# Where a hybrid decoder kernel loads its token rows, and who adds the squares of its latents

## The edit

Token rows 2 to 5 (and two later ones) are loaded behind later units, and are squared later. ScalarE squares two latent chunks before it splits the fourth latent-query unit, the other two after. GpSimd adds the four chunks' squares; TensorE then sums one column per tile of the result, 4 tiles for the keys' latents and 2 for the queries'. The mean of the token rows moves behind the first latent-query chunk on VectorE.

```diff
-SQUARES_AFTER = {13: 2, 17: 2, 21: 2, 26: 1, 27: 1, 31: 1, 32: 1, 35: 1, 37: 1}
+SQUARES_AFTER = {13: 2, 19: 2, 23: 2, 27: 1, 28: 1, 31: 1, 32: 1, 35: 1, 37: 1}
 SQUARED_AT_KEY = {15: 2}
-SQUARED_AT_CQ = {1: 6}
-SQUARED_AT_GATE = {0: 8, 2: 10, 4: 12}
+SQUARED_AT_CQ = {0: 4, 3: 6}
+SQUARED_AT_GATE = {1: 8, 3: 10, 5: 12}
...
+            def added(squares, signal):
+
+                for c in range(1, KL):
+                    pool.wait_ge(signal, c + 1)
+                    ins = nc.gpsimd.tensor_tensor(squares[:, 0, :], squares[:, 0, :], squares[:, c, :], ALU.add)
+                    if c < KL - 1:
+                        link(ins)
+                ins.then_inc(signal, 1)
+
+            added(sq_c, s_sqc)
             factors(F_X, P, 2)
+            added(cq_sq, s_cqsq)
...
             splits(unit("cq", 3))
-            input_squares(4)
-            splits(unit("cq", KL))
...
-            for j in range(KL):
-                latents_high(j)
+            latents_high(0)
+            latents_high(1)
+            splits(unit("cq", KL))
+            latents_high(2)
+            latents_high(3)
             rotary_halves()
...
-                dve.wait_ge(s_sum, KL + 1)
+                dve.wait_ge(s_sum, 2)
...
-                dve.wait_ge(s_sum, KL)
+                dve.wait_ge(s_sum, 1)
...
-            input_mean()
             for j in range(KL):
                 latents_low(j)
...
                 if j:
                     latent_queries_low(j - 1)
+                if j == 0:
+                    input_mean()
                 if j == 1:
                     latent_mean()
...
-            def token_sums(dst, squares):
-
-                for t in range(2):
-                    for c, v in enumerate(squares):
-                        mm = nc.tensor.matmul(dst[:, t:t + 1], v[:, t * OWN:t * OWN + P], ones[:, 0:1],
-                                              start=c == 0, stop=c == len(squares) - 1)
+            def token_sums(dst, squares, step, tiles):
+
+                for t in range(tiles):
+                    mm = nc.tensor.matmul(dst[:, t:t + 1], squares[:, t * step:t * step + P], ones[:, 0:1],
+                                          start=True, stop=True)
                 mm.then_inc(s_sum, 1)
...
-            def latent_sums(c):
-
-                pe.wait_ge(s_sqc, c + 1)
-                for t in range(TT):
-                    mm = nc.tensor.matmul(sums_bank[:, t:t + 1], sq_c[:, c, t * P:(t + 1) * P], ones[:, 0:1],
-                                          start=c == t == 0, stop=c == KL - 1 and t == TT - 1)
-                mm.then_inc(s_sum, 1)
...
             for j in range(KL):
                 window_chunk(N_CQ + j, rows_of("cq", j), inputs)
-                if j < 2:
-                    latent_sums(2 * j)
-                    latent_sums(2 * j + 1)
+                if j == 1:
+                    pe.wait_ge(s_sqc, KL + 1)
+                    token_sums(sums_bank, sq_c[:, 0, :], P, TT)
...
                 if j == 0:
-                    pe.wait_ge(s_cqsq, KL)
+                    pe.wait_ge(s_cqsq, KL + 1)
                     pe.wait_ge(s_tab, TAB_PARTS)
-                    token_sums(bank[3], [cq_sq[:, c, :] for c in range(KL)])
+                    token_sums(bank[3], cq_sq[:, 0, :], OWN, 2)
                     spread(bank[2])
```

## What the kernel has to compute

```python
def rms_norm(x, g):
    xf = x.astype(jnp.float32)
    y = xf * lax.rsqrt(jnp.mean(xf * xf, axis=-1, keepdims=True) + EPS)
    return (y * g.astype(jnp.float32)).astype(x.dtype)

def mla_mixer(h, cos, sin, w_in, g_qa, w_q_up, g_kva, w_kv_up, g_qn, g_kn, w_o):
    proj = h @ w_in                      # h = rms_norm(x): (1, 512, 2048)
    c_q, c_kv, k_rope, gate = jnp.split(proj, [512, 1024, 1088], axis=-1)
    q = (rms_norm(c_q, g_qa) @ w_q_up).reshape(B, S, 16, 192)
    kv = (rms_norm(c_kv, g_kva) @ w_kv_up).reshape(B, S, 16, 256)
    ...
    o = dense_causal_attention(q, k, v).reshape(B, S, 2048)
    return (o * jax.nn.silu(gate)) @ w_o
```

## The kernel as it stood

| | before |
|---|---|
| three timed runs, median (lowest to highest) | 640.67 us (623.06 to 642.87) |
| the profiled execution's own time | 622.72 us |
| its span, slowest core | 620.9 us |
| TensorE matmul busy | 591.8 us (95%) |
| VectorE, ScalarE, GpSimd busy | 338.5, 324.3, 164.4 us |
| chain that ended last | PE 71%, DMA 12%, ACT 7%, DVE 6% |

### Profiler output for the unedited kernel

The page is one execution under the profiler, slowest core; times in us unless marked ns, Lnnn a source line. Parts: engine busy times, 40 slices in busy tenths (PEclk is TensorE's granted clock), DMA queues, the critical chain, the costliest instruction groups (busy, mean ns, idle before and its releaser), DMA issues.

```text
span 620.9 us, 9109 instructions; the slowest of 8 cores (613.9 to 620.9 us)
## 1 busy us (share of the span) xinstructions
PE 591.8 (95%) x3436; PEld 461.4 (74%) x3436; DVE 338.5 (55%) x651; ACT 324.3 (52%) x641; POOL 164.4 (26%) x193
## 2 busy tenths in 40 slices
PE   5999899999999998999999998998989999999996
PEld 4788899999999876888888887998973333443631
DVE  3694645788698755645745645645540152654121
ACT  4565877787787736655645544746550212333100
POOL 0580000032112462740921912234341021110000
PEclk9999799999999999999999999999999999999999
DMA  8996788966666430103213024699999999999996
GB/s 216 319 288 194 230 240 262 295 203 207 206 200 207 137 106 1 69 0 94 77 32 105 35 67 138 198 307 325 306 302 321 338 316 305 332 333 315 329 336 210
DMA packets 37947, 131.94 MB, mean 212 GB/s; under 512 B 4240, under 2 KB 4496, under 8 KB 37904
## 3 DMA queue, kind: packets, MB, share of 16 engines
q1 hardware_dynamic: 37904, 131.37, 67.5%
HBM read 130.83 MB, written 0.52 MB: 212 GB/s over the span
## 4 chain that ended last, share of the span: by engine, by line
PE 71%; DMA 12%; ACT 7%; DVE 6%; issue 2%; POOL 1%; SPq 0%; DVEq 0%; ACTq 0%
PE bank L1736 16%; PE bank L2116 10%; PE bank L1740 8%; PE bank L1757 6%; PE bank L1759 6%; PE bank L1758 6%; PE bank L2101 4%; DMA raw_a<-in_wo 3%; DMA raw_c<-in_wob 3%; PE bank L2105 2%; PE bank L2013 2%; DMA raw_a<-in_ckv 2%; DMA xk_raw<-in_xk 2%; ACT high_a L748 2%; DMA raw_a<-in_qup 1%
## 5 line engine op out<-in xcount | busy, mean ns | idle before, releaser
L1161 DVE TENSOR_TENSOR low_a<-raw_a,high_a 128x1024 fp32r<-128x1024 f32 (+1 forms) x110 | 130.6, 1201 | 75.4 <-ACT high_a L748 74.6
L748 ACT ACTIVATE high_a<-raw_a 128x1024 fp32r<-128x1024 f32 (+1 forms) x116 | 114.7, 1004 | 56.0 <-DMA raw_a<-in_wo 25.0
L1736 PE MATMUL bank<-xq,high_a 128*128 128x384 f32 x320 | 95.8, 366 | 0.0
L1740 PE MATMUL bank<-xq,low_a 128*128 128x192 f32 x320 | 78.2, 255 | 0.0
L1736 PE MATMUL bank<-qn,high_a 128*128 128x384 f32 x256 | 74.2, 361 | 3.7 <-POOL low_a L661 3.7
L1740 PE MATMUL bank<-qn,low_a 128*128 128x192 f32 x256 | 62.1, 252 | 1.0 <-DVE qn L1161 1.0
L1740 PEld LDWEIGHTS bank<-xq,low_a 128*128 128x128 f32 x320 | 61.8, 194 | 0.0
L1736 PEld LDWEIGHTS bank<-xq,high_a 128*128 128x128 f32 x320 | 60.9, 191 | 0.2 <-issue 0.2
L1757 PE MATMUL bank<-high_a,c_hi 128*128 128x512 f32 x128 | 50.7, 396 | 1.1 <-DVE kr_l L1161 1.1
L1736 PEld LDWEIGHTS bank<-qn,high_a 128*128 128x128 f32 x256 | 47.4, 188 | 4.1 <-issue 4.1
L1759 PE MATMUL bank<-high_a,c_lo 128*128 128x512 f32 x128 | 49.9, 390 | 0.0
(11 more groups left out here) (295 smaller groups left out, 1219.4 us busy)
## 6 DMA issues: line engine op xcount, KB each, us to landing
raw_a<-in_gate SPq DMA_DIRECT2D x32, 512.0 KB, 4.8
raw_a<-in_wo SPq DMA_DIRECT2D x32, 512.0 KB, 6.2
raw_c<-in_bin SPq DMA_DIRECT2D x31, 512.0 KB, 8.7
raw_b<-in_bin SPq DMA_DIRECT2D x30, 512.0 KB, 9.5
raw_c<-in_wob SPq DMA_DIRECT2D x22, 512.0 KB, 15.3
raw_a<-in_qup SPq DMA_DIRECT2D x12, 512.0 KB, 5.0
raw_b<-in_kvw SPq DMA_DIRECT2D x10, 512.0 KB, 8.2
raw_b<-in_wob SPq DMA_DIRECT2D x10, 512.0 KB, 17.8
```

The costliest lines, as they stand in the source:

```text
L748: return nc.scalar.activation(dst, src, ACT.Copy)
L1161: return nc.vector.tensor_tensor(dst, src, high.bitcast(F32), ALU.subtract)
L1736: return nc.tensor.matmul(dst[:, 0:2 * WIN].rearrange("p (a w) -> p a w", a=2), w_hi[:, cols], both, start=first, stop=last)
L1740: return nc.tensor.matmul(dst[:, 0:WIN], w_lo[:, cols], highs, start=False, stop=False)
```

## Forecast, written ahead of the run

TensorE was taken to set the pace. Gap 5.6, low clock 1.7 and sums 0.9 and 1.3 made 9.5 us; less 2.5 for ScalarE and loads, 7 us: from 622.7 to about 616 us, range 611 to 637.

## Timing with the edit

The edit cost 1.7% of the run time.

The changed kernel took 632.96 us (median of four timed runs, 632.46 to 635.89); the kernel before took 631.87 us (median of four, 622.7 to 642.87). Some executions come out some per cent longer, with the cores of a die at a lower granted clock, and every ratio in this document leaves them out; of the four before, 622.7 and 623.06 us are left. The ratio of changed to before is 1.0172, 95% interval 1.0118 to 1.0226: slower by 1.7%. The profiled execution took 633.39 us.

The account below looks back on a forecast made before the run.

Parts of the forecast that it names:

- The hole that the change was made for: TensorE at 60 to 75 us: 2.36 us waiting for latents' squares, 3.38 us of sums, latent-query chunk 1 only at 71.11.
- TensorE sets the pace: Claim that TensorE bounds the kernel: busy throughout 75 to 90 us, while the DMA share is 0.67.
- The sum at that point: Forecast gain up to latent-query chunk 2: gap 5.6 us, low clock 1.7 us, later latent sums 0.9 us; 8.2 us.
- 5.6 us of gap: Between latent-query chunks 0 (ended near 65.5 us) and 1 (began 71.11 us): about 5.6 us of TensorE's gap goes.
- 1.7 us of low clock: Low clock after the gap goes if TensorE doesn't idle: near 1.7 us, estimated from the mean clock of 0.77.
- 0.9 us of sums: Later latent group of one-column sums, near 79 us: 16 records fall to 8, saving 0.9 us.
- GpSimd's adds would cost TensorE less than 1 us: GpSimd's adds should end about when latent-query chunk 1 does, costing TensorE less than 1 us.
- The gain should pass to the end, because later loads are released by work of TensorE: From the early stretch to the kernel's end: TensorE's work releases later loads, so the gain of 7 us should last.
- 5.6 us of one-column matmuls: Sums between latent-query chunks 0 and 1 (3.38 us), plus savings in later latent (0.9) and query sums (1.3).
- The charge of 2.5 us for ScalarE and the loads: Taken off for ScalarE's two token-row squares, some 2 us, and loads in a shorter stretch already at DMA share 0.90.
- the 9.5 us that it added up as gain: Gain before the charge: gap 5.6 us, low clock 1.7 us, fewer one-column sums 0.9 and 1.3 us.
- The way to a slower kernel: After chunk 1 and first gate: waits for GpSimd's sum or late unit, low clock, blocked queue; 627 us; over 2% slower: 0.04.

## Afterwards

### Why the prediction was wrong

It forecast a gain of about 7 us, from 622.7 to 616 us, with 0.89 on a change within 2%. The kernel got slower by 1.7% (interval 1.2 to 2.3%), 632.96 us. The hole that the change was made for did close; the step from there to the end failed.

**The main cause.** All weights and all token rows go through one load queue in program order, and a load of token rows waits until ScalarE has squared the rows that its slot holds. The change put the squares of rows 4 to 11 one to two chunks later and moved their loads back by too little: rows 8, 9, 10 and 11 are loaded behind the same units as before. So the queue stood still, weights and all: 39.4 us of such waits between 50 and 160 us instead of 13.2, up to 11.9 us at a time. TensorE then ran out of split weights. The later squaring points alone, put into the kernel before, made it slower by 2.5% (ratio 1.0247, interval 1.0210 to 1.0284). With the squares of rows 4 to 11 taken forward again in the changed kernel, the ratio to before was 1.0008 (0.9977 to 1.0039). With the squaring points left late and only the loads of rows 6 to 11 moved back by two units, it was 1.0047 (1.0030 to 1.0064) in place of 1.0172. One side of the pair takes the loss away and the other takes most of it, so what costs is the distance between a square and the load that needs it. The rest, 0.5%, goes with waits for tables and queries that ScalarE makes behind its squares; that this is their cause is argued, not shown.

**TensorE sets the pace, and there is a hole at 60 to 75 us: right.** The hole closed. Matmul work in that stretch rose from 12.64 us at a mean granted clock of 0.77 to 14.38 us at full clock. Latent-query chunk 2 began at 70.39 us instead of 79.4.

**The sum at that point: right.** 5.6 us of gap, 1.7 us of low clock and 0.9 us of sums were forecast up to there, 8.2 us. Between the slowest cores of the two traces 9 us came, and 8 us by the medians over all cores.

**GpSimd's adds would cost TensorE less than 1 us: right.** Three adds of 1.3 us ended near 67.7 us and were needed at 69.4. With the sums changed alone, in the kernel before, TensorE did wait 1.9 us for GpSimd once, because the squares came later there; the ratio was 0.9978 (0.9956 to 1.0001), no loss.

**"The gain should pass to the end, because later loads are released by work of TensorE": this step failed.** In the profile before, the queue did wait mostly for TensorE to give ring slots back (38.6 and 37.2 us in 50 to 160 us, against 13.2 for ScalarE). But every load behind token rows also waits for ScalarE, and the diff moved just that release: in the changed kernel the queue waited 39.4 us for it. The prediction never laid the new places of the loads and of the squares side by side. Weight unit 31 is where it shows. The load of token row 8 stands behind it in both kernels and needs the square of row 6. Before, that square was made after gate chunk 0; now it is made after gate chunk 1 (units 26 and 27), and by then units 28 to 31 are all that has been sent ahead. That an early gain passes to the end is not borne out without such a delay either: the sums changed alone take 5.6 us of one-column matmuls off TensorE by the prediction's terms (3.4, 0.9 and 1.3); the queue waited 9.9 us for ScalarE with them, less than before, and the gain was 0.2%, at most 0.4%.

**The charge of 2.5 us for ScalarE and the loads was mis-sized.** It was given for some 2 us of squares on ScalarE and for a shorter stretch in which the loads must fit. By the prediction's own sum the charge came to about 20 us, the 9.5 us that it added up as gain and the 10.7 us that were lost (622.7 to 633.39). In the traces the 9 us lead had shrunk to 3.7 us when the query sums began (90.4 against 94.1 us), 3.3 us of it in one wait for `cos_t`, a table that ScalarE copies behind two squares of token rows; and behind them the gate stage took 113.0 us instead of 104.3 (medians over the cores). With the squares of rows 4 to 11 taken forward, the queue still stood 18.2 us at token rows, TensorE worked 12.52 of the 15 us from 75 to 90 us, and no gain against before was left.

**The way to a slower kernel was named and priced too low.** That the queue stays behind the blocked token rows, units come late and the clock falls at each wait stood there as the strongest other way, with 627 us; slower by over 2% had a chance of 0.04. All but the wait for GpSimd's sum, which stood there too, is what happened, at 633 us. The fall of the clock was part of it: 0.89 of full in 105 to 120 us and 0.77 in 135 to 150, with 1.00 before in both. The Trainium skill, "TensorE: Matmul & The Clock Gate", Part 1, has this clock in two states, 1.2 and 2.4 GHz, and ties them to how busy the array has been. The trace agrees: the clock stood at 0.50 of full, the lower state, in 142 to 146 us, just after a wait of 4.2 us, and at 0.74 on average in 90 to 94 us, just after the wait of 3.3 us.

What stays open: how much the early start is worth with no load held at all. No kernel here had that; of those with the early start the nearest kept 14.6 us of such waits, and all kept the one of about 4.8 us ahead of the first gate units.

### What to carry to other kernels

When a load can wait for an engine's work and other loads stand behind it in one queue, the work's place in its engine's order and the load's place in the queue are one setting. Write for each such load which unit is in use when its release comes, and how many units the ring then still holds. A gap closed early on is a gain only if the loads behind it are released earlier too: look at the queue's own list of waits, and at who is in it, before passing a gain on to the end.

### What the runs showed of the hardware that was not expected

One program came out quite unevenly over the cores once its queue was held: the last gate chunk was joined between 202.1 and 215.5 us in the changed kernel, a spread of 13.4 us, against 5.5 us before (195.8 to 201.3). The median core's span grew by 7.0 us (618.5 to 625.5), the slowest core's by 10.7 (620.9 to 631.6). With the later squaring points alone the spread was 9.1 us (205.7 to 214.8), and with the squares taken forward again 4.7 us (195.3 to 200.0). The profiles don't show why one core fared worse than another.
